# The first feed-forward's down linear as seven block products, with activations stored by quarters

## The diff under test

The down linear becomes seven products of quarter matrices in place of eight: tokens, features and outputs are each halved, and seven sums or differences of quarters are multiplied. Each product has 11 chunks x 4 output blocks x 3 parts of 256 columns. The product is added with its gate, or with minus the gate, to the quarters of x that it belongs to. Sums of weight quarters are made in DRAM by GpSimd's queue, during the mixer and the up linear; the sums for the second feed-forward move behind the first. The activations are stored as float32 quarters (`a1`), the differences for the first two products are made by VectorE in the up stage, and the other products' high parts are made by ScalarE and low parts by GpSimd while the products run. Weights may lie in three kinds of places (`kept`, `next`, and `input`, the memory of h). The final norm's squares move into the following qk linear.

```diff
+    def products(self, group, weights, sums):
+        for p in range(PRODUCTS):
+            w = self.io[weights][PLAIN[p], :, :] if p in PLAIN else self.io[sums][SUM_AT[p], :, :]
+            for i in range(PER_PRODUCT):
+                first, beyond = i * SLOT, min((i + 1) * SLOT, HC * T)
+                self.tile(group, w[:, first:beyond], beyond - first, 2 * i, (beyond - first) // T)
...
-    for o in range(KC):
-        l.block("down", "w_ffn_down", o)
+    l.products("down", "w_down1", "down1_sums")
...
-                a_hi = sb(ffn, "a_hi", [P, FC, T], F32R)
-                a_lo = sb(ffn, "a_lo", [P, FC, T], F32R)
+                with ExitStack() as behind_inputs:
+                    next_w = sb(behind_inputs, "next_w", [P, NEXT_KEPT, 2, SLOT], F32R)
+                a1 = sb(ffn, "a1", [P, 2, FC, T // 2])
+                with ExitStack() as first_weights_only:
+                    w1_late = sb(first_weights_only, "w1_late", [P, HC * T])
+                    w1_early = sb(first_weights_only, "w1_early", [P, HC * T])
+                a1_hi = sb(ffn, "a1_hi", [P, HC, 2, T // 2], F32R)
+                a1_lo = sb(ffn, "a1_lo", [P, HC, 2, T // 2], F32R)
+                apart = sb(ffn, "apart", [P, HC, T // 2])
...
+        FIRST, SECOND, BOTH = range(KC // 2), range(KC // 2, KC), (0, 1)
+        DOWN_TARGETS = [((FIRST, (0,), -1),), ((SECOND, (0,), 1), (FIRST, (1,), 1)), ((SECOND, (0,), 1),), ((FIRST, BOTH, 1),),
+                        ((SECOND, BOTH, 1),), ((SECOND, (1,), -1), (FIRST, (1,), 1)), ((FIRST, (1,), 1),)]
+        DOWN_BANKS = [(0, 1), (2, 3), (0, 1), (4, 5), (2, 3), (0, 1), (2, 3, 4, 5)]
...
# TensorE
-            for o in range(KC - 1):
-                b = (turn + o) % 6
-                linear(W["down"] + 3 * o, 3, b, a_hi, a_lo, (s_a_hi, s_a_lo) if o == 0 else None)
-                freed[b] = (s_x1f, o + 1)
...
+            def down_product(p, j, i):
+                (hi, lo), w = kept_at(W["down"] + PER_PRODUCT * p + j // 2)[0], slice(j % 2 * T + i * P, j % 2 * T + (i + 1) * P)
+                b, columns = down_place(p, i)
+                if j == 0 and columns == HALVES[0]:
+                    free(b)
+                opens = j == 0 and columns == HALVES[0] and p != 2
+                dst, high_of, low_of = bank[b][:, columns], a1_hi[:, j, p % 2, :], a1_lo[:, j, p % 2, :]
+                e.matmul(dst, hi[:, w], high_of, start=opens, stop=False, skip_group_check=True)
+                e.matmul(dst, lo[:, w], high_of, start=False, stop=False, skip_group_check=True)
+                return e.matmul(dst, hi[:, w], low_of, start=False, stop=j == HC - 1, skip_group_check=True)
...
+            for n in range(PRODUCTS * PER_PRODUCT - BY_BLOCK):
+                p, part = divmod(n, PER_PRODUCT)
+                e.wait_ge(s_lo, W["down"] + n + 1)
+                for j in range(2 * part, min(2 * part + 2, HC)):
+                    down_inputs(p, j)
+                    for i in range(KC // 2):
+                        done = down_product(p, j, i)
+                        if j == HC - 1 and i < KC // 2 - 1:
+                            done.then_inc(s_down_block.sem, 1)
+                done.then_inc(s_used, 1)
...
+                if n == 32:
                     third_sum(0)
-                elif k == 6:
+                elif n == 34:
                     third_spread(0)
...
# ScalarE
+            def down_high(p, i):
+                j, count = 2 * i, min(2, HC - 2 * i)
+                e.wait_ge(s_used, W["down"] + PER_PRODUCT * (p - 2) + i + 1)
+                e.activation(a1_hi[:, j:j + count, p % 2, :], a1_part(p, j, count), ACT.Copy).then_inc(s_a_hi, 1)
...
# VectorE
+            def add_product(p, at, i):
+                blocks_of, halves, sign = DOWN_TARGETS[p][at]
...
+                gate = mod[:, 5 * KC + o:5 * KC + o + 1] if sign > 0 else minus_gate[:, o:o + 1]
+                e.scalar_tensor_tensor(out=x_of, in0=src, scalar=gate, in1=x_of, op0=ALU.mult, op1=ALU.add).then_inc(s_x1f, 1)
...
+                elif n == 38:
+                    third_plain(0, 5)
+                    third_lo(0, 4)
+                    add_third_squares(1, 2)
+                    third_plain(0, 6)
+                    third_lo(0, 5)
+                    add_third_squares(1, 3)
+                low(kept_beyond(n))
...
# GpSimd
+            def sum_of_quarters(n):
+                p, i = list(SUMMED)[n // PER_PRODUCT], n % PER_PRODUCT
+                one, other = SUMMED[p]
+                part = slice(i * SLOT, min((i + 1) * SLOT, HC * T))
+                moved(e.dma_start(down1_sums[SUM_AT[p], :, part], io["w_down1"][one, :, part]))
+                e.wait_ge(*s_w1_moved.at(16 * moves))
+                moved(e.dma_start(down1_sums[SUM_AT[p], :, part], io["w_down1"][other, :, part], accum_op=ALU.add))
+            summed = 0
+            for kind, *of in MIXER:
+                if kind == "turn" and of[0] in (CBLK - 1, 2 * CBLK - 1):
+                    e.wait_ge(s_max, of[0] + 1)
+                    bias((of[0] + 1) // CBLK + 1)
+                elif kind in ("product", "context") and of[-1] and not (kind == "product" and of[0][0] == "k") and of[1] >= W["a1"]:
+                    e.wait_ge(s_used, of[1] + 1)
+                    sum_of_quarters(summed)
+                    summed += 1
...
+            def down_low(p, i):
+                j, count = 2 * i, min(2, HC - 2 * i)
+                e.wait_ge(s_a_hi, split_count(p, j))
+                e.tensor_tensor(a1_lo[:, j:j + count, p % 2, :], a1_part(p, j, count), a1_hi[:, j:j + count, p % 2, :].bitcast(F32),
+                                ALU.subtract).then_inc(s_a_lo, 1)
...
-                    e.wait_ge(s_used, W["up"] + 20 + 2 * (PER_PRODUCT * n + i))
+                    e.wait_ge(s_used, W["qk2"] + 1 + 2 * (PER_PRODUCT * n + i))
```

More of the change, by code:

```diff
@@ L177, in load_order @@
         l.block("up2", "w_up2", FC + f)
[L178 to L182, removed]
+    l.products("down2", "w_down2", "down2_sums")
     return l
@@ L430, in two_blocks, with down_places, kept_beyond @@
         low, high = slice(0, P // 2), slice(P // 2, P)
-        down2_sums = nc.dram_tensor("down2_sums", (1 + len(SUMMED), P, HC * T), F32, kind="Internal").ap()
-        loads = load_order({**io, "down2_sums": down2_sums})
+        down1_sums, down2_sums = (nc.dram_tensor(f"down{n}_sums", (1 + len(SUMMED), P, HC * T), F32, kind="Internal").ap() for n in (1, 2))
+        loads = load_order({**io, "down1_sums": down1_sums, "down2_sums": down2_sums})
         W = loads.first
         N_TILES = len(loads.tile_load)
+        def down_places():
+            last_at = {("kept", t % KEPT): t for t in range(W["down"] - KEPT, W["down"])}
+            last_at.update({("input", n): W["down"] - 1 for n in range(RESIDENT)})
+            last_at.update({("next", n): NEXT_FREE[n] for n in range(NEXT_KEPT)})
+            placed = {}
+            for t in range(W["down"], W["qk2"] + 7):
+                kinds = ("kept", "next", "input") if t < H_FREE else ("kept", "next")
+                places = [("kept", t % KEPT)] if t >= W["qk2"] + 4 else [place for place in last_at if place[0] in kinds]
+                place = min(places, key=lambda of: last_at[of])
+                placed[t], last_at[place] = (place, last_at[place]), t
+            return placed
+        H_FREE = W["down"] + 5 * PER_PRODUCT
+        PARTS_FREE = 3 * PER_PRODUCT + 1
+        NEXT_FREE = [W["down"] + PARTS_FREE] * (NEXT_KEPT - 1) + [H_FREE]
+        DOWN_PLACES = down_places()
+        def kept_beyond(n):
+            t = W["down"]
+            while t in DOWN_PLACES and DOWN_PLACES[t][1] <= W["down"] + n:
+                t += 1
+            return min(t, W["down"] + n + KEPT + RESIDENT + 1 + max(0, n - PARTS_FREE + 3) // 3)
         def kept_at(t):
             u, n, m = t - W["up"], t - W["out2"], t - W["down2"]
+            if t in DOWN_PLACES:
+                (kind, at), last = DOWN_PLACES[t]
+                if kind == "kept":
+                    return (w_hi[:, at, :], w_lo[:, at, :]), last
+                if kind == "next":
+                    return (next_w[:, at, 0, :], next_w[:, at, 1, :]), last
+                return tuple(h[:, 2 * at:2 * at + 2, :].rearrange("p k n -> p (k n)") for h in (h_hi, h_lo)), last
             if u in (0, 1, 6):
@@ L668, in split_count, with added_products, x1_count, down_place @@
             return j + 1 if p < 2 else HC + PER_PRODUCT * (p - 2) + j // 2 + 1
+        DOWN_TURN = (UP_TURN + 2 * FC) % 6
+        QK2_TURN = DOWN_TURN
+        FIRST, SECOND, BOTH = range(KC // 2), range(KC // 2, KC), (0, 1)
+        DOWN_TARGETS = [((FIRST, (0,), -1),), ((SECOND, (0,), 1), (FIRST, (1,), 1)), ((SECOND, (0,), 1),), ((FIRST, BOTH, 1),),
+                        ((SECOND, BOTH, 1),), ((SECOND, (1,), -1), (FIRST, (1,), 1)), ((FIRST, (1,), 1),)]
+        DOWN_BANKS = [(0, 1), (2, 3), (0, 1), (4, 5), (2, 3), (0, 1), (2, 3, 4, 5)]
+        SQUARE_ORDER = ([*FIRST, *SECOND], [*SECOND, *FIRST])
```

(223 more changed lines are left out.)

147 lines of the change are left out of this document (64 added, 83 removed).

## The computation

```python
def _conv_ffn(h, w_up, conv_w, conv_b, w_down):
    gate, up = jnp.split(h @ w_up, 2, axis=-1)        # 1024 -> 2 x 2816
    gate = _dwconv(gate, conv_w, conv_b)
    return (jax.nn.silu(gate) * up) @ w_down          # 2816 -> 1024
...
        x = x + mod_l[5] * _conv_ffn(h2, ffn_w_up[l], ffn_conv_w[l], ffn_conv_b[l], ffn_w_down[l])
    return _rmsnorm(x, final_norm_g)
...
        h = rms_norm(x, norm_mix_pre[l])              # the second block begins
        proj = h @ w_in[l]
```

## Baseline

| | |
|---|---|
| time, median of 3 runs | 1342.7 us (1342.64 to 1342.8) |
| profiled execution, its own time | 1343.83 us |
| its span, first to last instruction | 1342.5 us |
| TensorE busy (PE) | 1328.7 us, 99% |
| weight loads (PEld, beside the matmuls) | 1106.1 us, 82% |
| VectorE (DVE) busy | 826.3 us, 62% |
| ScalarE (ACT) busy | 628.9 us, 47% |
| GpSimd (POOL) busy | 54.6 us, 4% |
| granted TensorE clock, mean | 0.998 |
| DMA | 193.46 MB, mean 144 GB/s |

### One profiled run, no edit

How to read it: one execution, slowest core, us unless ns; L and a number is a source line. 1 busy time by engine, 2 the same in 40 slices (tenths; PEclk the granted TensorE clock), 3 DMA queues, 4 the chain that set the end, 5 groups by cost and what they waited for, 6 DMA issues and landing times.

```text
span 1342.5 us, 17461 instructions
## 1 busy us (share of the span) xinstructions
PE 1328.7 (99%) x6892; PEld 1106.1 (82%) x6892; DVE 826.3 (62%) x1171; ACT 628.9 (47%) x911; POOL 54.6 (4%) x73
## 2 busy tenths in 40 slices
PE   9999999999999999999999999999999999999998
PEld 7787877898888888889888777888898888888886
DVE  5679875785554443334535544444877956666897
ACT  6646768553333333223424555333734333434764
POOL 0000000000001111111000000000000500000000
PEclk9999999999999999999999999999999999999999
DMA  9734412423357676776232212233504625333764
GB/s 378 311 123 150 148 53 82 151 80 141 141 189 193 179 190 177 202 181 171 87 110 69 73 63 71 71 97 121 190 17 175 257 94 142 110 97 114 221 208 135
DMA packets 55152, 193.46 MB, mean 144 GB/s; under 512 B 6368, under 2 KB 8672, under 8 KB 53664
## 3 DMA queue, kind: packets, MB, share of 16 engines
q1 hardware_dynamic: 46448, 156.04, 34.4%
q0 software_dynamic: 8624, 36.31, 10.7%
HBM read 184.46 MB, written 28.05 MB: 158 GB/s over the span
## 4 chain that ended last, share of the span: by engine, by line
PE 94%; DVE 3%; ACT 1%; issue 1%; DMA 0%; SPq 0%; DVEq 0%; ACTq 0%
PE banks L693 25%; PE banks L697 25%; PE banks L694 25%; PE banks L1450 3%; PE banks L1448 3%; PE banks L1449 3%; PE banks L1014 1%; PE banks L857 1%; PE banks L997 1%; PE banks L868 1%; PE banks L860 1%; PE banks L1269 1%; PE banks L1305 1%; PE banks L985 1%; PE banks L830 1%
## 5 line engine op out<-in xcount | busy, mean ns | idle before, releaser
L693 PE MATMUL banks<-h_hi,w_hi 128*128 128x512 f32 (+1 forms) x1208 | 458.0, 381 | 0.2 <-issue 0.2
L694 PE MATMUL banks<-h_hi,w_lo 128*128 128x512 f32 (+1 forms) x1208 | 453.9, 377 | 0.0
L697 PE MATMUL banks<-h_lo,w_hi 128*128 128x512 f32 (+1 forms) x1208 | 449.6, 378 | 0.2 <-DVE h_lo L2559 0.2
L2092 DVE TENSOR_TENSOR w_lo<-raw_w,w_hi 128x1024 fp32r<-128x1024 f32 (+2 forms) x212 | 248.7, 1179 | 229.5 <-ACT w_hi L1486 229.4
L1486 ACT ACTIVATE w_hi<-raw_w 128x1024 fp32r<-128x1024 f32 (+2 forms) x212 | 211.3, 1002 | 185.0 <-PE banks L697 165.9
L693 PEld LDWEIGHTS banks<-h_hi,w_hi 128*128 128x128 f32 x1208 | 227.6, 188 | 46.3 <-issue 5.6
L694 PEld LDWEIGHTS banks<-h_hi,w_lo 128*128 128x128 f32 x1208 | 227.7, 188 | 40.1
L697 PEld LDWEIGHTS banks<-h_lo,w_hi 128*128 128x128 f32 x1208 | 224.7, 188 | 43.1 <-DVE h_lo L2559 0.5
L693 PE MATMUL banks<-a_hi,w_hi 128*128 128x512 f32 (+1 forms) x198 | 72.5, 366 | 0.0
L694 PE MATMUL banks<-a_hi,w_lo 128*128 128x512 f32 (+1 forms) x198 | 72.3, 365 | 0.0
L697 PE MATMUL banks<-a_lo,w_hi 128*128 128x512 f32 (+1 forms) x198 | 72.3, 365 | 0.0
(11 more groups left out here) (361 smaller groups left out, 1995.9 us busy)
## 6 DMA issues: line engine op xcount, KB each, us to landing
raw_w<-in_w_ffn_up SPq DMA_DIRECT2D x44, 512.0 KB, 4.4
raw_w<-in_w_up SPq DMA_DIRECT2D x44, 512.0 KB, 4.0
down_sums<-in_w_down POOLq DMA_DIRECT2D x40, 512.0 KB, 5.3
raw_w<-down_sums SPq DMA_DIRECT2D x25, 512.0 KB, 4.2
raw_w<-in_ada_rows SPq DMA_DIRECT2D x24, 512.0 KB, 3.9
early<-in_ada_turned SPq DMA_DIRECT2D x8, 1024.0 KB, 17.2
raw_w<-in_w_gates SPq DMA_DIRECT2D x16, 512.0 KB, 3.2
raw_w<-in_w_ffn_down SPq DMA_DIRECT2D x16, 448.0 KB, 3.8
```

Source lines behind the costliest of these rows:

```text
L693: e.matmul(dst, lhs_hi, rhs_hi, start=first, stop=False)
L694: e.matmul(dst, lhs_lo, rhs_hi, start=False, stop=False)
L697: return e.matmul(dst, lhs_hi, rhs_lo, start=False, stop=last)
L2092: e.tensor_tensor(lo[:, 0:n], raw[:, i % RAW, 0:n], hi[:, 0:n].bitcast(F32), ALU.subtract).then_inc(s_lo, 1)
```

## Timing with the edit

Run time stayed within half a per cent, up by 0.15%.

The changed kernel takes 1344.88 us (median; 1343.18 to 1346.84) against 1342.74 before (1342.6 to 1343.79): a ratio of 1.0015, 95% interval 1.0009 to 1.0021. It is slower by about 2 us where 9 us less was forecast, and its times lie further apart. The profiled span is 1343.4 us, the mean granted clock 0.994.

The account below looks back on a forecast made before the run. TensorE was taken to bound the down linear: 104.4 + 15.8 = 120.2 us before, 110.9 us after, 9.3 us less, with 0.5 us allowed for a wait. Forecast 1333.9 us, between 1331.7 and 1338, against 1342.74 measured before.

Parts of the forecast that it names:

- The size of the gain: Down linear on TensorE: 924 matmuls of 256 columns take 110.9 us instead of 120.2 us, 9.3 us less.
- What is added lies beside it: Down linear: added weight splitting and low parts run beside TensorE's matmuls, fitting the 2.9 us in which a weight slot is used.
- allowance of 0.5 us for a short wait: Where the norm's halves are squeezed between the last products' weights: a short wait, 0.5 us allowed.
- VectorE's time: Down products: VectorE needs 1.2 us for a weight's low part, within a slot of 2.9 us.
- the stretch held up as a model: Second feed-forward: it already feeds such products, taking 104.8 us for 464 matmuls with no gap.
- GpSimd's own term: Down products: the inputs' low parts (512 elements) cost GpSimd half of its 2.2 us for 1024.
- The prediction's strongest way to the other side: Last two products: weight splitting falls behind, sums delay attention's tables, 11 us of stalls, time 1345 us; slower given 0.05.

## Looking back

### Why the prediction was wrong

The main cause: TensorE, which had no wait to speak of in this stretch before (0.3 us), stood 5.1 and 3.0 us at the two sums of the norm behind the down linear, because VectorE delivered the sums of squares late, and it ran at a lower granted clock for some us after each stand. Three changes of order take away these two stands, but for 1.1 us, and nothing of the arithmetic: weights are split at most 8 slots ahead, a finished product's additions stand ahead of the weights, and TensorE asks for the second sum 24 matmuls later. With them the kernel takes 1332.84 us instead of 1344.88. These 12 us, which cover the 11 us between forecast and result, are 7 us of waits (8.1 us less 1.1 that remain) and about 5 us of slow clock. Counting gives the same 5 us: 41 matmuls, the two sums and a spread behind the stands took 11.3 us, and the same work takes 6.4 us with the spacings at the higher clock.

Point by point:

- The size of the gain was right. The prediction put 924 matmuls of 256 columns at 0.120 us in place of 120.2 us, 9.3 us less. The changed kernel runs its products at that rate up to 600 us (721 matmuls in 86.3 us). In the re-ordered one the linear lasts 112.1 us from its first matmul to the next linear's first, where it lasted 121.5 us before (the first sum and its spread lie inside in both), and the whole kernel is 9.6 us faster than the kernel before (1342.48 to 1332.84).
- The step that failed is "What is added lies beside it", with its allowance of 0.5 us for a short wait where the norm's halves meet the last products' weights. The term measured about 13 us in the changed kernel (8.1 us of waits and some 5 us of slow clock). The place was right for the first stand; the second, in the next linear, the prediction did not have. It added up durations per slot (one weight tile), saw them fit into 2.9 us, and did not follow the order in which VectorE has to do them, nor where TensorE's program asks for the result. What a wait costs in clock it put at nothing.
- One mis-sized input to this was VectorE's time. It was taken as 1.2 us for a weight's low part, and the stretch held up as a model, the second down linear, has no GpSimd work beside it. With GpSimd subtracting at the same time it took 1.46 to 1.63 us, and a 256-element addition 1.46 instead of 0.42 us; with GpSimd's part cut to two columns they were 1.22 and 0.42 us again, the first stand fell from 5.1 to 0.8 us, and the time to 1337.49 us. Operations with one operand in PSUM did not change (0.47 us either way). The price could be read before: in the kernel before, beside GpSimd's six subtractions in the second feed-forward, the same low parts took 1.91 us. The Trainium skill, page "SBUF — State Buffer", section "Who interferes with whom", says that a VectorE instruction with two SBUF inputs contends with a GpSimd instruction that reads SBUF, and that one with at most one SBUF input, outside the 2-port modes, does not; the trace agrees on both (1.46 to 1.63 us against 1.22, and 0.47 us either way).
- GpSimd's own term was too small as well. The prediction halved a mean of 2.2 us for 1024 elements to 1.1 us. That mean mixes two sizes: 1024 elements took 2.43 us and 512 took 1.30 us in the kernel before. In the products 512 elements took 1.7 to 1.8 us in the mean.
- So the move to GpSimd was no relief: with the low parts back on VectorE alone the kernel took 1342.14 us, 2.7 us less than with GpSimd, and VectorE was busy 69.9 us of the 86.3 instead of 67.3 us, for 20 us of work taken over.
- The other half of the lateness is order. VectorE splits weights up to 12 slots ahead, and a finished product's additions stand behind that: the fifth product's began 7 us after it was finished. Splitting only 8 slots ahead cut the first stand to 2.0 us (1340.16 us). Putting the additions ahead of the weights alone cut it only to 3.8 us (1340.47 us): weights of earlier slots still came first, and the squares of the sum waited in the same kind of queue, on ScalarE behind weight splits and on VectorE behind three low parts. What the supply of weights adds by itself was not tried.
- The second stand has its own cause, since it stayed at 3.0 us with GpSimd's part cut away. As the program reads, one half of one block was left to add and square at the end of the down linear before, and now halves of four blocks are, while TensorE still asks for the sum after 24 matmuls of the next linear. Which of VectorE's tasks there weighs most was not tried. Asking for it after all 48 of the first two tiles took the stand away, but for 1.1 us further down, and brought 1340.42 us.
- The prediction's strongest way to the other side, that weight splitting falls behind and the attention's tables come late, at 1345 us, had the right time by luck: neither the weights nor the attention's tables were waited for. GpSimd's hold on VectorE is not the loss itself: in the fastest kernel it is still there (1.46 us), and neither sum is waited for.

### What to carry to other kernels

When a tight engine gets shorter work, look at each point where its program takes a small result of a helper (here two sums of a norm), and write down when the helper gets to it in its own order, behind its prefetching: its busy share (78% here) does not say it. Take durations for a helper from a stretch where its neighbours do what they will do, and one size at a time; two-input VectorE work beside two-input GpSimd work is not additive. Work done far ahead should stand behind work that is needed next, and a result should be asked for as late as the buffers allow.

### What the runs showed of the hardware

A stand of TensorE can cost more than its length. At the first sum, stands of 0.8 and 2.0 us left the granted clock at 1.00, and the 256-column matmuls behind them started every 0.12 us. Behind stands of 3.7, 3.8, 4.3 and 5.1 us the next 13, 15, 15 and 17 matmuls started every 0.21 us. It is not the length alone: at the second sum 16 matmuls were slow behind a stand of 2.0 us, and 21 or 22 behind stands of 3.0 to 3.1 us. Each of these counts is from one execution, and why the two places differ is open.

GpSimd is slowed as well: its subtractions of 512 elements took 1.7 to 1.8 us in the mean in the products, the shortest 1.29 us, which is about what one of that size took in the kernel before (1.30 us). The profile's durations on GpSimd are rough.
